# Expert loop: gate and up products as one run of 512-column matmuls, with the slot transposes behind it

## The chip, the cores and the metric

The kernel runs on one core of a Trainium2 chip. The metric is device time in microseconds (us) of one execution, the median of several. The engines named below are PE (TensorE, matmuls), PEld (PE's weight loads, which overlap matmuls), DVE (VectorE), ACT (ScalarE), POOL (GpSimd) and SP (SyncE, which issues the big DMA loads).

## The reference, cut to what matters

Two trunk layers run over 264 tokens (256 of a prompt and 8 samples). Each layer ends in a mixture of 64 experts, of which each token takes 8. In numpy terms one expert layer is:

```python
scores = sigmoid(x @ w_router)                  # x: 264 tokens x 1024
combine = top-8 weights of each token           # 264 x 64, most of it zero
for e in range(64):
    hg = x @ w_gate[e]                          # 1024 -> 256
    hu = x @ w_up[e]                            # 1024 -> 256
    hw = silu(hg) * hu * combine[:, e]
    routed += hw @ w_down[e]                    # 256 -> 1024
```

All data are float32. Nothing outside this loop is touched by the change.

## The kernel before, in words

The 64 experts of a layer are taken two at a time: 32 pairs a layer, 64 in the kernel. For each expert up to 64 chosen tokens are gathered, so a pair fills 128 rows: rows 0 to 63 for the first expert (`e` = 0), 64 to 127 for the second. The two experts' matmuls run side by side in the two column halves of PE's array (`psum[64 * e:64 * e + 64, ...]`).

Weights stand in `ring`, 12 slots of 1 MB. A pair uses six: two gate, two up, two down. The slots of one pair are `s0` to `s0 + 5` (gate `s0`, `s0 + 1`; up `s0 + 2`, `s0 + 3`; down `s0 + 4`, `s0 + 5`), so the ring holds two pairs. SP refills a slot when the counter `unit_used` says that PE is done with it; `eload` says that a slot's load has landed.

Each engine has its program written out by hand, in order, and waits on counters. For one pair (four of them stand in the loop's body, 8 turns a layer):

- PE, from line 1105: the gate product (`product(0)`, 16 matmuls of 256 columns into bank 0), three small transposes (`slots()`, which turn the choice of tokens for the pair after next), the up product (`product(1)`, 16 of 256 columns into bank 1), then the *back* products: 8 matmuls of 264 columns, which send the results of the pair before to their tokens, one per tile `c` of the model width. They go round three PSUM banks, so tile `c` waits until DVE has added tile `c - 3` (`cb_add`). Then two transposes of the hidden values (`ht`), eight of the gathered rows for the next pair (`rows_in`), and the down product (8 matmuls of 512 columns).
- ACT, from line 1414: `gsil` = silu of bank 0, then `slot_tokens`, which copies the turned slots to `selT`; then copies of `ht`, of the rows, and of half of the down result.
- DVE, from line 1898: `choose`, `take_weights`, then `take_slots` (lines 1872 to 1876: waits for `selT` of this turn, makes row numbers for a gather), then the weighting that makes `ghid` (line 1910: silu times up times the token's weight), then `add_back` (line 1887), eight additions into `yacc` that free the banks of the back products; at the end a copy of the other half of the down result.
- POOL gathers rows for the pair after next once `take_slots` has their numbers.

Of the kernel before, what the change touches and what calls it, by code (L numbers as in the profile page):

```python
# [17 lines left out]
ALU = mybir.AluOpType  # L18
# [3 lines left out]
P = 128  # L22
# [147 lines left out]
def build(nc, ins, outs):  # L170
# [12 lines left out]
    with ExitStack() as ctx:  # L183
# [507 lines left out]
        def _(pe):  # L691
            def mm(out, lhsT, rhs, start=True, stop=True):
                return nc.tensor.matmul(out, lhsT, rhs, start=start, stop=stop)  # L693

            def tr(out, in_):
                return nc.tensor.transpose(out, in_, ident[0:in_.shape[0], 0:in_.shape[0]])  # L696
# [325 lines left out]
            def moe(l):  # L1022
# [76 lines left out]
                with pe.Fori(first, end) as r:  # L1099

                    pe.wait_ge(S["gat_a"], r * GAT_R + 16)
                    pe.wait_ge(S["selT_sb"], r * SEL_R + 2)
                    rows_in(xg[0], r * CB_R + BACK0)
                    with pe.Fori(0, NTURN) as i:
                        for b in range(EBODY):
                            done1 = r * NPAIR + i * EBODY + (b + 1)
                            nb = (b + 1) % 2
                            s0 = eslot((b % 2) * PU)

                            def arrived_units(kind):  # L1110
                                for e in range(2):
                                    pe.wait_ge(eload[s0 + 2 * kind + e], r * (RU // ESLOTS * 16) + i * 32 + 16 * (b // 2 + 1))

                            def product(kind):
                                arrived_units(kind)
                                for c in range(DT):
                                    for e in range(2):
                                        x = mm(psum[64 * e:64 * e + 64, kind, 0:DE], xgT[:, c, 64 * e:64 * e + 64],
                                               ring[:, s0 + 2 * kind + e, c * DE:(c + 1) * DE], c == 0, c == DT - 1)
                                        if c == DT - 1:  # L1120
                                            x.then_inc(S["unit_used"], 1)

                            pe.wait_ge(S["xt_sb"], r * XT_R + i * 8 + (2 * b + 2))
                            pe.wait_ge(S["gsil"], done1 - 1 + ONE)
                            product(0)

                            pe.wait_ge(S["sel"], r * SEL_R + i * EBODY + (b + 3))
                            slots()

                            pe.wait_ge(S["ghid"], done1 - 1 + ONE)  # L1130
                            product(1)

                            pe.wait_ge(S["os_a"], done1 - 1 + ONE)
                            pe.wait_ge(S["os_b"], done1 - 1 + ONE)
                            for c in range(DT):
                                pe.wait_ge(S["cb_add"], r * CB_R + i * 32 + (8 * b + max(c - 2, 0)) + BACK0)
                                mm(psum[:, back_bank(c), 0:T], gout_tiles[:, c], selT[(b + 3) % 4]).then_inc(S["cb_mm"], 1)

                            pe.wait_ge(S["ghid"], done1 + ONE)
                            for j in range(2):  # L1140
                                last = tr(psum[:, 0, (2 + j) * P:(3 + j) * P], ghid[:, j])
                            last.then_inc(S["ht_mm"], 1)

                            pe.wait_ge(S["gat_" + "ab"[nb]], r * GAT_R + i * 32 + 16 * ((b + 1) // 2 + 1))
                            pe.wait_ge(S["selT_sb"], r * SEL_R + i * EBODY + (b + 3))
                            rows_in(xg[nb], r * CB_R + i * 32 + (8 * b + 6) + BACK0)

                            pe.wait_ge(S["ht_sb"], done1 + ONE)
                            arrived_units(2)
                            for n in range(2):  # L1150
                                for j in range(2):
                                    for e in range(2):
                                        x = mm(psum[64 * e:64 * e + 64, 2 + n, :], ghT[:, j, 64 * e:64 * e + 64],
                                               ring[:, s0 + 4 + e, j * D + n * 512:j * D + n * 512 + 512], j == 0, j == 1)
                                        if n == 1 and j == 1:
                                            x.then_inc(S["unit_used"], 1)

                    pe.wait_ge(S["gat_b"], (r + 1) * GAT_R)
                    pe.wait_ge(S["os_a"], (r + 1) * NPAIR + ONE)
                    pe.wait_ge(S["os_b"], (r + 1) * NPAIR + ONE)  # L1160
                    for c in range(DT):
                        pe.wait_ge(S["cb_add"], r * CB_R + (DT * NPAIR + max(c - 2, 0)) + BACK0)
                        mm(psum[:, back_bank(c), 0:T], gout_tiles[:, c], selT[3]).then_inc(S["cb_mm"], 1)
                    pe.wait_ge(S["xt_sb"], (r + 1) * XT_R)
                    with pe.If(r + 1 < end):
                        first_slots(r + 1, 0)
                        first_slots(r + 1, 1)
# [94 lines left out]
        def _(act):  # L1262
# [111 lines left out]
            def moe(l):  # L1374
# [35 lines left out]
                with act.Fori(first, end) as r:  # L1410
                    act.wait_ge(S["unit_used"], r * RU + ONE)
                    rows_in(r * XT_R)
                    with act.Fori(0, NTURN) as i:
                        for b in range(EBODY):
                            done1 = r * NPAIR + i * EBODY + (b + 1)
                            used0 = r * RU + i * (EBODY * PU) + b * PU
                            act.wait_ge(S["unit_used"], used0 + 2 + ONE)
                            act.wait_ge(S["ghid"], done1 - 1 + ONE)
                            f(gsil, psum[:, 0, 0:DE], ACT.Silu).then_inc(S["gsil"], 1)
                            act.wait_ge(S["slot_tr"], r * SEL_R + i * EBODY + (b + 3))  # L1420
                            slot_tokens((b + 2) % 4)
                            act.wait_ge(S["ht_mm"], done1)
                            act.wait_ge(S["unit_used"], used0 + 4 + ONE)
                            f(ghT, psum[:, 0, 2 * P:4 * P].rearrange("p (j s) -> p j s", j=2), ACT.Copy).then_inc(S["ht_sb"], 1)
                            rows_in(r * XT_R + i * 8 + (2 * b + 2))
                            act.wait_ge(S["unit_used"], used0 + 6 + ONE)
                            f(gout_tiles[:, :, 0:64], psum[:, 2, :].rearrange("p (d c) -> p c d", c=DT), ACT.Copy).then_inc(S["os_a"], 1)
                    with act.If(r + 1 < end):
                        for j in range(2):
                            act.wait_ge(S["slot_tr"], (r + 1) * SEL_R + (j + 1))  # L1430
                            slot_tokens(j)
# [42 lines left out]
        def _(dve):  # L1474
# [331 lines left out]
            def moe(l):  # L1806
# [91 lines left out]
                with dve.Fori(first, end) as r:  # L1898
                    with dve.Fori(0, NTURN) as i:
                        for b in range(EBODY):  # L1900
                            done1 = r * NPAIR + i * EBODY + (b + 1)
                            used0 = r * RU + i * (EBODY * PU) + b * PU
                            choose(i * 8 + (2 * b + 4))
                            take_weights(b, i * 8 + 2 * b, r * XT_R + i * 8 + (2 * b + 2))
                            take_slots((b + 2) % 4, r * SEL_R + i * EBODY + (b + 3))

                            dve.wait_ge(S["gsil"], done1 + ONE)
                            dve.wait_ge(S["wt_set"], done1 + ONE)
                            dve.wait_ge(S["unit_used"], used0 + 4 + ONE)
                            V.scalar_tensor_tensor(ghid.rearrange("p j f -> p f j"), gsil.rearrange("p (f j) -> p f j", j=2), wt[:, b:b + 1], psum[:, 1, 0:DE].rearrange("p (f j) -> p f j", j=2), ALU.mult, ALU.mult).then_inc(S["ghid"], 1)  # L1910
                            dve.wait_ge(S["cb_add"], r * CB_R + i * 32 + 8 * b + BACK0)
                            add_back(r * CB_R + i * 32 + 8 * b)
                            dve.wait_ge(S["unit_used"], used0 + 6 + ONE)
                            V.tensor_copy(gout_tiles[:, :, 64:128], psum[:, 3, :].rearrange("p (d c) -> p c d", c=DT)).then_inc(S["os_b"], 1)  # L1914
# [90 lines left out]
```

## Time and profile before

| | us |
|---|---|
| median of 3 runs | 1551.16 |
| lowest, highest run | 1548.31, 1555.3 |
| the profiled execution, its span from first to last instruction | 1551.6 |

The profile is one execution. It says for each engine when each instruction ran, and what ended the idle time before it. The two expert loops run from about 334 to 848 us and from about 985 to 1500 us and take two thirds of the span; the page gives PE as busy for 95% of all of it. [...] Starts of instructions are measured; the ends of matmuls are modelled, so the working below goes from start to start.

### The profile page before, as it was taken

The page shows a single profiled execution, that of the slowest core. Times are in us where ns is not written, and L with a number is a line of the kernel's source. Part 1 is how long each engine was busy: PE and PEld are TensorE (multiplying, and loading weights), DVE is VectorE, ACT ScalarE, POOL GpSimd, SP SyncE. Part 2 cuts the span into 40 slices and gives each one's busy share as a digit, 9 for nine tenths or more (in the row PEclk, how much of TensorE's full clock was granted, in tenths as well). Part 3 has the DMA queues.
Part 4 walks back from the last instruction along what each step waited for, and adds up shares of the span by engine and source line. Part 5 has one row for each costly group of instructions (what it writes and reads, how often), then busy time and mean ns, then how long its engine had stood idle before and what let it go on. Part 6 is the DMA issues. An engine that isn't in the chain of part 4 may idle for free. (4 is left out here: it accounts for less than half of the span.)

```text
span 1551.6 us, 29339 instructions
## 1 busy us (share of the span) xinstructions
PE 1472.9 (95%) x11071; PEld 982.9 (63%) x11071; DVE 626.2 (40%) x1628; ACT 299.1 (19%) x624; POOL 116.3 (7%) x122
## 2 busy tenths in 40 slices
PE   5999889989999999999998999799999999999996
PEld 2767777556666666666665688666666666666664
DVE  2038573723334343433335233733433334343434
ACT  0013112311111111111113221321111111111112
POOL 0000143000000000000000000100000000000000
PEclk8999798999999999999999999899999999999998
DMA  9996524779999999999993871389999999999971
GB/s 390 362 366 272 178 55 182 285 299 404 409 420 420 410 417 412 412 415 410 418 401 144 329 296 44 120 338 400 419 415 418 419 411 413 417 414 417 413 294 29
DMA packets 81361, 523.24 MB, mean 337 GB/s; under 512 B 14213, under 2 KB 14341, under 8 KB 21019
## 3 DMA queue, kind: packets, MB, share of 16 engines
q1 hardware_dynamic: 68587, 495.84, 78.6%
q0 software_dynamic: 12720, 26.63, 5.1%
q8 instruction: 40, 0.66, 0.2%
q14 instruction: 14, 0.11, 0.0%
HBM read 537.18 MB, written 4.74 MB: 349 GB/s over the span
## 5 line engine op out<-in xcount | busy, mean ns | idle before, releaser
L693 PE MATMUL psum<-ring,arena 128*64 128x256 f32 (+2 forms) x5552 | 706.7, 412 | 4.3 <-ACT arena L1264 2.3
L693 PEld LDWEIGHTS psum<-ring,arena 128*64 128x64 f32 (+1 forms) x5552 | 369.8, 139 | 297.8 <-issue 160.9
L1264 ACT ACTIVATE arena<-psum 128x256 f32<-128x256 f32 (+4 forms) x464 | 210.4, 489 | 1024.2 <-PE psum L693 529.0
L693 PE MATMUL psum<-arena 128*128 128x264 f32 (+2 forms) x1840 | 285.5, 324 | 4.1 <-DVE arena L1720 2.1
L693 PEld LDWEIGHTS psum<-arena 128*128 128x128 f32 (+1 forms) x1840 | 225.1, 171 | 62.7 <-issue 28.4
L1887 DVE TENSOR_TENSOR arena<-arena,psum 128x264 f32<-128x264 f32 x528 | 226.6, 429 | 9.3 <-PE psum L693 2.0
L693 PE MATMUL psum<-hT,ring 128*128 128x264 f32 x928 | 215.8, 390 | 6.2 <-DVE hT L1587 2.7
L693 PEld LDWEIGHTS psum<-hT,ring 128*128 128x128 f32 x928 | 176.4, 192 | 48.3 <-issue 19.9
L1914 DVE COPY arena<-psum 128x512 f32<-128x512 f32 x64 | 44.3, 692 | 274.1 <-PE psum L693 274.1
L654 POOL DMA_INDIRECT arena<-h_rows,slot_idx x68 | 67.6, 995 | 972.7 <-DVE slot_idx L1876 916.6
L696 PE MATMUL psum<-K,arena 128*128 128x128 f32 (+4 forms) x961 | 125.6, 270 | 7.3 <-DMA arena<-h_rows,slot_idx 5.4
L696 PEld LDWEIGHTS psum<-K,arena 128*128 128x128 f32 (+4 forms) x961 | 105.5, 139 | 42.2 <-issue 30.9
L1910 DVE SCALAR_TENSOR_TENSOR arena<-arena,psum 128x256 f32<-128x256 f32 x64 | 42.7, 667 | 163.9 <-PE psum L693 163.9
L1873 DVE CUSTOM_DVE_ANT_0 arena<-arena,K 128x264 f32<-128x264 f32 x68 | 29.4, 433 | 196.7 <-ACT arena L1264 196.7
L693 PE MATMUL psum<-arena,ring 64*64 64x64 f32 (+2 forms) x576 | 61.2, 293 | 10.4 <-issue 4.5
L693 PE MATMUL psum<-ring,cT 128*32 128x512 f32 x384 | 54.3, 683 | 14.8 <-DMA ring<-in_w_mod 14.8
L693 PEld LDWEIGHTS psum<-arena,ring 64*64 64x64 f32 (+1 forms) x576 | 52.1, 181 | 17.6 <-issue 8.3
L1868 DVE TENSOR_TENSOR arena<-K,arena 88x384 f32<-88x384 f32 x68 | 37.1, 545 | 10.7 <-ACT arena L1264 8.3
L693 PEld LDWEIGHTS psum<-ring,cT 128*32 128x32 f32 x384 | 10.9, 121 | 42.6 <-issue 30.6
L693 PE MATMUL psum<-arena,K 128*32 128x66 f32 (+2 forms) x348 | 27.6, 294 | 8.3 <-ACT arena L1264 8.2
L1264 ACT ACTIVATE ring<-psum 128x264 f32<-128x264 f32 (+3 forms) x24 | 13.2, 566 | 92.3 <-PE psum L693 80.8
L693 PEld LDWEIGHTS psum<-arena,K 128*32 128x32 f32 (+2 forms) x348 | 19.3, 141 | 17.1 <-ACT arena L1264 13.8
(210 smaller groups left out, 478.8 us busy)
## 6 DMA issues: line engine op xcount, KB each, us to landing
ring<-in_moe_w_gate SPq DMA_DIRECT2D x128, 1024.0 KB, 11.4
ring<-in_moe_w_up SPq DMA_DIRECT2D x128, 1024.0 KB, 12.6
ring<-in_moe_w_down SPq DMA_DIRECT2D x128, 1024.0 KB, 9.5
ring<-in_w_mod SPq DMA_DIRECT2D x48, 1024.0 KB, 9.0
ring<-in_ab_w_in SPq DMA_DIRECT2D x13, 1024.0 KB, 7.8
ring<-in_gm_w_in SPq DMA_DIRECT2D x8, 1024.0 KB, 8.6
ring<-in_ab_w_out SPq DMA_DIRECT2D x4, 1024.0 KB, 5.7
ring<-in_gm_w_out SPq DMA_DIRECT2D x4, 1024.0 KB, 6.9
```

Of the source, the lines that this page charges most:

```text
L654: pool.indirect_dma_start(xg[jj % 2], None, h_rows[l], bass.IndirectOffsetOnAxis(slot_idx[:, jj:jj + 1], 0), bounds_check=T - 1, oob_is_er ...
L693: return nc.tensor.matmul(out, lhsT, rhs, start=start, stop=stop)
L696: return nc.tensor.transpose(out, in_, ident[0:in_.shape[0], 0:in_.shape[0]])
L1264: return nc.scalar.activation(out, in_, func, **kw)
L1868: V.tensor_tensor(slotsel[0:TR], iota, over(p, CAP), ALU.is_equal).then_inc(S["sel"], 1)
L1873: V.tensor_tensor_reduce(sel_tok, selT[jj], K[:, C_IOTA:C_IOTA + T], 1.0, float(NO_ROW), ALU.mult, ALU.add, idxf[:, jj:jj + 1]).then_inc(S ...
L1887: V.tensor_tensor(yacc[:, c, :], yacc[:, c, :], psum[:, back_bank(c), 0:T], ALU.add).then_inc(S["cb_add"], 1)
L1910: V.scalar_tensor_tensor(ghid.rearrange("p j f -> p f j"), gsil.rearrange("p (f j) -> p f j", j=2), wt[:, b:b + 1], psum[:, 1, 0:DE].rearr ...
L1914: V.tensor_copy(gout_tiles[:, :, 64:128], psum[:, 3, :].rearrange("p (d c) -> p c d", c=DT)).then_inc(S["os_b"], 1)
```

## The change: what it does

Gate and up become one run of 16 matmuls. Each takes as its moving operand 256 columns of a gate slot and 256 of the up slot two further on in the ring (`s0 + e : s0 + e + 3 : 2`) and writes 512 columns, a whole row of bank 0: gate in columns 0 to 255, up in 256 to 511. The run waits for all four slots at its start and releases all four at its end (`then_inc(..., 4)` on the last matmul). The slot transposes come behind the run instead of between the products. The `ht` transposes move to bank 1. ACT's silu waits for the count of four slots instead of two; DVE's weighting reads up from bank 0.

```diff
-                            def product(kind):
-                                arrived_units(kind)
+                            def gate_and_up():
+                                arrived_units(0)
+                                arrived_units(1)
                                 for c in range(DT):
                                     for e in range(2):
-                                        x = mm(psum[64 * e:64 * e + 64, kind, 0:DE], xgT[:, c, 64 * e:64 * e + 64],
-                                               ring[:, s0 + 2 * kind + e, c * DE:(c + 1) * DE], c == 0, c == DT - 1)
-                                        if c == DT - 1:
-                                            x.then_inc(S["unit_used"], 1)
+                                        x = mm(psum[64 * e:64 * e + 64, 0, :], xgT[:, c, 64 * e:64 * e + 64],
+                                               ring[:, s0 + e:s0 + e + 3:2, c * DE:(c + 1) * DE], c == 0, c == DT - 1)
+                                x.then_inc(S["unit_used"], 4)
 
                             pe.wait_ge(S["xt_sb"], r * XT_R + i * 8 + (2 * b + 2))
                             pe.wait_ge(S["gsil"], done1 - 1 + ONE)
-                            product(0)
+                            pe.wait_ge(S["ghid"], done1 - 1 + ONE)
+                            gate_and_up()
 
                             pe.wait_ge(S["sel"], r * SEL_R + i * EBODY + (b + 3))
                             slots()
-
-                            pe.wait_ge(S["ghid"], done1 - 1 + ONE)
-                            product(1)
...
-                                last = tr(psum[:, 0, (2 + j) * P:(3 + j) * P], ghid[:, j])
+                                last = tr(psum[:, 1, j * P:(j + 1) * P], ghid[:, j])
...
-                            act.wait_ge(S["unit_used"], used0 + 2 + ONE)
+                            act.wait_ge(S["unit_used"], used0 + 4 + ONE)
                             act.wait_ge(S["ghid"], done1 - 1 + ONE)
                             f(gsil, psum[:, 0, 0:DE], ACT.Silu).then_inc(S["gsil"], 1)
                             act.wait_ge(S["slot_tr"], r * SEL_R + i * EBODY + (b + 3))
                             slot_tokens((b + 2) % 4)
                             act.wait_ge(S["ht_mm"], done1)
-                            act.wait_ge(S["unit_used"], used0 + 4 + ONE)
-                            f(ghT, psum[:, 0, 2 * P:4 * P].rearrange("p (j s) -> p j s", j=2), ACT.Copy).then_inc(S["ht_sb"], 1)
+                            f(ghT, psum[:, 1, 0:2 * P].rearrange("p (j s) -> p j s", j=2), ACT.Copy).then_inc(S["ht_sb"], 1)
```

PE's instructions for the second pair of the loop's body, before (`L1127` is the register step of the wait ahead of `slots()`, `L1136` that ahead of the back products; source matmuls are counted here, not PE's instructions):

```order
L693 MATMUL psum<-ring,arena 64x256 [waits eload0,eload1,gsil,xt_sb]
L693 MATMUL psum<-ring,arena 64x256 x15
L1127 REGISTER_ALU
L696 MATMUL psum<-K,arena 128x88 [waits sel]
L696 MATMUL psum<-K,arena 128x88 x2
L693 MATMUL psum<-ring,arena 64x256 [waits eload3,eload2,ghid]
L693 MATMUL psum<-ring,arena 64x256 x15
L1136 REGISTER_ALU [waits os_b,os_a]
L693 MATMUL psum<-arena 128x264 [waits cb_add] x3
```

The same place on PE in the changed kernel:

```order
L693 MATMUL psum<-ring,arena 64x512 [waits eload1,eload0,eload2,ghid,eload3,gsil,xt_sb]
L693 MATMUL psum<-ring,arena 64x512 x15
L1128 REGISTER_ALU
L696 MATMUL psum<-K,arena 128x88 [waits sel]
L696 MATMUL psum<-K,arena 128x88 x2
L1134 REGISTER_ALU [waits os_b,os_a]
L693 MATMUL psum<-arena 128x264 [waits cb_add] x3
```

The two runs of 16 have become one, and the three slot transposes now stand directly ahead of the back products, with nothing between.

DVE's instructions for the second pair in the changed kernel, from `take_slots` (`L1869` to `L1873`) by the weighting (`L1907`) to the first addition of `add_back` (`L1884`):

```order
L1869 REGISTER_ALU
L1870 ISA arena<-arena,K 128x264 [waits selT_sb]
L1870 ISA arena 128x1
L1873 CAST slot_idx<-arena 128x1 [waits idxf]
L1904 REGISTER_ALU
L1906 REGISTER_ALU [waits wt_set,gsil]
L1907 SCALAR_TENSOR_TENSOR arena<-arena,psum 128x128x2 [waits unit_used]
L1908 REGISTER_ALU
L1883 REGISTER_ALU [waits cb_add]
L1884 TENSOR_TENSOR arena<-arena,psum 128x264 [waits cb_mm]
```

In the kernel before the same rows stand there with line numbers three higher (`L1873`, `L1876`, `L1910`, `L1887`): on DVE nothing has moved, but what `selT_sb` waits for now comes after both products.

## Rows read from the trace of the kernel before

**Rows 1.** The page: busy time and share by engine; granted clock in 40 slices.

```profile
PE 1472.9 (95%) x11071; PEld 982.9 (63%) x11071; DVE 626.2 (40%) x1628; ACT 299.1 (19%) x624; POOL 116.3 (7%) x122
...
PEclk8999798999999999999999999899999999999998
```

**Rows 2.** Two pairs: length; PE, PEld, DVE, ACT, POOL busy; PEclk; DMA share; GB/s.

```profile
600.46:632.20 31.74, 31.74 (x221) 19.85 (x218) 11.99 (x32) 5.41 (x12) 1.98 (x2) 1.00 1.01 415
```

**Rows 3.** Timeline of PE in one pair: start us, length us, operation, count.

```profile
600.46 0.60 PE L693 MATMUL psum<-ring,arena 128*64 128x256 f32 x4
...
603.70 0.39 PE L693 MATMUL psum<-ring,arena 128*64 128x256 f32 x2
...
604.01 0.45 PE L696 MATMUL psum<-K,arena 88*128 88x88 f32 x3
...
604.39 3.67 PE L693 MATMUL psum<-ring,arena 128*64 128x256 f32 x32
...
607.68 0.39 PE L693 MATMUL psum<-ring,arena 128*64 128x256 f32 x2
...
608.00 3.83 PE L693 MATMUL psum<-arena 128*128 128x264 f32 x16
...
611.66 1.25 PE L696 MATMUL psum<-K,arena 128*128 128x128 f32 x10
...
612.85 3.65 PE L693 MATMUL psum<-ring,arena 128*64 128x512 f32 x16
...
613.75 1.03 PE L693 MATMUL psum<-ring,arena 128*64 128x512 f32 x4
...
615.47 1.03 PE L693 MATMUL psum<-ring,arena 128*64 128x512 f32 x4
...
616.33 0.60 PE L693 MATMUL psum<-ring,arena 128*64 128x256 f32 x4
```

**Rows 4.** Timeline of DVE: L1910 of the first and last pair of layer 0.

```profile
338.35 0.67 DVE L1910 SCALAR_TENSOR_TENSOR arena<-arena,psum 128x256 f32<-128x256 f32 x1 [2.52 <-PE psum L693]
...
830.32 0.67 DVE L1910 SCALAR_TENSOR_TENSOR arena<-arena,psum 128x256 f32<-128x256 f32 x1 [2.58 <-PE psum L693]
```

**Rows 5.** Timeline of SP: loads issued to the ring in one pair.

```profile
604.26 1.03 SPq L516 DMA_DIRECT2D ring<-in_moe_w_gate  x2
608.09 0.84 SPq L516 DMA_DIRECT2D ring<-in_moe_w_up  x2
616.52 0.84 SPq L516 DMA_DIRECT2D ring<-in_moe_w_down  x2
```

**Rows 6.** DMA issues from 480 to 640 us: KB each, median us to landing.

```profile
ring<-in_moe_w_up SPq DMA_DIRECT2D x21, 1024.0 KB, 13.5
...
ring<-in_moe_w_gate SPq DMA_DIRECT2D x20, 1024.0 KB, 12.7
```

**Rows 7.** Timeline of ACT, DVE and PE weight loads in that pair.

```profile
604.23 0.38 ACT L1264 ACTIVATE arena<-psum 128x256 f32<-128x256 f32 x1 [2.93 <-PE psum L693]
...
604.51 0.39 ACT L1264 ACTIVATE arena<-psum 128x264 f32<-128x264 f32 x1
...
605.41 0.15 DVE L1876 CAST slot_idx<-arena 128x1 uint32<-128x1 f32 x1
...
608.14 0.67 DVE L1910 SCALAR_TENSOR_TENSOR arena<-arena,psum 128x256 f32<-128x256 f32 x1 [2.58 <-PE psum L693]
...
608.75 0.43 DVE L1887 TENSOR_TENSOR arena<-arena,psum 128x264 f32<-128x264 f32 x1
...
609.23 0.19 PEld L693 LDWEIGHTS psum<-arena 128*128 128x128 f32 x1
...
611.86 0.43 DVE L1887 TENSOR_TENSOR arena<-arena,psum 128x264 f32<-128x264 f32 x1
```

**Rows 8.** Two stretches outside the expert loops, same columns as rows 2.

```profile
190.00:230.00 40.00, 35.29 (x1216) 33.83 (x1213) 30.54 (x52) 4.54 (x9) 16.88 (x15) 1.00 0.14 36
...
850.00:900.00 50.00, 46.86 (x280) 32.18 (x277) 13.09 (x38) 11.47 (x26) 1.67 (x2) 0.91 0.88 346
```

More of the change, by code:

```diff
@@ L1909, in moe @@
                             dve.wait_ge(S["unit_used"], used0 + 4 + ONE)
-                            V.scalar_tensor_tensor(ghid.rearrange("p j f -> p f j"), gsil.rearrange("p (f j) -> p f j", j=2), wt[:, b:b + 1], psum[:, 1, 0:DE].rearrange("p (f j) -> p f j", j=2), ALU.mult, ALU.mult).then_inc(S["ghid"], 1)
+                            V.scalar_tensor_tensor(ghid.rearrange("p j f -> p f j"), gsil.rearrange("p (f j) -> p f j", j=2), wt[:, b:b + 1], psum[:, 0, DE:2 * DE].rearrange("p (f j) -> p f j", j=2), ALU.mult, ALU.mult).then_inc(S["ghid"], 1)
                             dve.wait_ge(S["cb_add"], r * CB_R + i * 32 + 8 * b + BACK0)
```

## The prediction, made before the changed kernel ran

> **What bounds the kernel now.** I read the page first: PE is busy for 95% of the span, DVE for 40%, and the clock is at its upper level over nearly all of it [rows 1]. Busy is an average, so I looked at two pairs of the expert loop by themselves: PE has no idle time in 31.74 us, DVE is busy for 11.99, and DMA stands at its full share too, at 415 GB/s [rows 2]. Which of PE and DMA sets the pace is read from the order of events. On PE one pair's pieces follow each other without a break, from the gate product's start at 600.46 to the next one's at 616.33: a pair takes 15.87 us [rows 3]. It takes that every time: the weighting on DVE runs at 338.35 in the first pair of layer 0 and at 830.32 in the 32nd, 491.97 us later, or 31 times 15.87 [rows 4]. A loop paced by DMA would show waits for loads and a jitter. The loads have room: the gate slots freed at 604.26 [rows 5] land 12.7 us later [rows 6], at 617.0, and are used again two pairs after 600.46, at 632.2, so 15 us late would still do. So each microsecond added to PE's sequence in a pair is paid 64 times, and one taken from it is gained 64 times, unless the loads then run out of room.
>
> **The change, part by part.** *The wide matmuls.* The 512-column form stands in the trace as the down product: four steps from 613.75 to 615.47, 0.43 us each. The 256-column form takes 15 steps from 600.46 to 603.70, 0.216 each [rows 3]. Thirty-two steps of 0.216 are 6.91 us; sixteen of 0.43 are 6.88. Width alone is worth 0.03 us a pair.
>
> *The joints.* Before, the back products start 608.00 - 600.46 = 7.54 us after the gate product. After, the last wide step starts at 15 x 0.43 = 6.45; before, the slots started 0.31 after a last step of 0.22 (603.70 to 604.01), that is 0.09 over the pace, so now 0.43 + 0.09 = 0.52 later; and the transposes take 0.38 (604.01 to 604.39) [rows 3]. The back products could start at 6.45 + 0.52 + 0.38 = 7.35, so the joints and the width give 0.19 us a pair. Without other effects this is 64 x 0.19 = 12 us gained.
>
> *The chain behind the moved slots.* Before, slots were turned half a product early: ACT copied them at 604.51 and DVE ended `take_slots` with the cast at 605.41, long before the up product ended at 607.68 plus a step, and DVE stood idle for 2.58 us until it could weight, at 608.14 [rows 3, 7]. After, the same chain begins only when both products are done, and DVE does it in its fixed order ahead of the weighting. I call the last wide step's start L, which is 600.46 + 6.45 = 606.91 on the clock of this pair.
> - Silu started 0.53 us after the gate product's last step (603.70 to 604.23); a step is now 0.21 longer, so it starts at L + 0.74 = 607.65.
> - The copy of the slots started 0.28 after silu (604.51). The other condition gives the same: 0.50 after the slot transposes began (604.01), now 606.91 + 0.52 + 0.50 = 607.93.
> - From that copy's start to the end of the cast is 605.41 + 0.15 - 604.51 = 1.05: 608.98.
> - The weighting follows; I allow 0.05 for its start (an estimate between nothing and the 0.2 that several small gaps would make): 609.03. Its other condition, the end of the products, is met earlier (0.46 after the last step at 607.68, now L + 0.67 = 607.58).
> - The first addition starts 0.61 after the weighting (608.14 to 608.75): 609.64.
> - PE's weight load for back tile 3 came 0.48 after that addition's start (608.75 to 609.23), once the bank was free: now 610.12.
> - From that load PE needs 2.43 us to the hidden values' transposes (609.23 to 611.66). Both engines go at the same pace there, 0.444 us a tile on DVE (608.75 to 611.86 in seven steps), so this stays: 612.55 [rows 3, 7].
>
> Before it was 611.66. A pair takes 0.89 us longer: PE does tiles 0 to 2, stands for about one microsecond in front of tile 3, and then follows DVE. What comes behind (transposes, rows, down) keeps its distances, since ACT is idle by then.
>
> *Costs at nothing.* Gate slots are now released at the end of the whole run. SP issued the down loads 0.62 us after the last down step (615.90, one step after 615.47, to 616.52), so the gate loads go out at L + 0.62 = 607.53 in place of 604.26, 3.3 us later, and the up loads at most about 1.1 us behind them (two gate issues took 1.03) [rows 3, 5]. Landing 13.5 us after that is 622.1; the next use is at 600.46 + 2 x 16.76 = 633.98. The cover is 12 us, and landing would have to take about twice as long before PE waited. The gather for the pair after next leaves some 3.4 us later and is wanted a whole pair on. ACT and DVE do the same work as before; fewer instructions on PE free nothing, since PE never waited for its own queue here.
>
> *A rule against the change.* A stop of a microsecond in each pair could also cost clock. In the trace PE kept the upper level of 2.4 GHz from 190 to 230 us with only 35.29 us busy of 40, and fell to a mean of 0.91 from 850 to 900, around the end of the expert loop [rows 8]; in the changed loop PE would be busy for some 15.8 of 16.8 us, more than in the first of these. The Trainium skill, "TensorE: Matmul & The Clock Gate", section "A second HAM failure mode: psum-queue depth-cycling", tells of a kernel whose short idles between groups of matmuls, one in each iteration, made the clock swing between its levels. By that rule the loop here would lose far more than the stall; the stretch at 190 us speaks against it, so it stands as a rival below.
>
> **The sum.** 64 x 0.89 = 57 us on the profiled span of 1551.6 gives 1608.6; the median of the runs is 0.4 lower than that span, so 1608. The unknown steps: the weighting's start (0 to 0.2 in place of 0.05), and the follow-up after tile 3, which could be shorter by the 0.19 of one weight load [rows 7] if the matmul starts as its load does, or longer by the same if a tile waits for its load as well; and 0.1 either way for the other joints of the chain. A pair then costs between 0.89 - 0.05 - 0.19 - 0.10 = 0.55 and 0.89 + 0.15 + 0.19 + 0.10 = 1.33 us more: 1586 to 1636.
>
> **The rivals.**
> 1. *The stall is hidden and the joints win.* The first addition would have to leave its bank before PE is at tile 3 by itself: 7.35 + 1.23 (608.00 to 609.23) = 609.04 on this clock, against 610.12. It decides if the chain is 1.1 us shorter than my sum, for instance if the copy of the slots did not wait for silu and the cast did not hold the weighting. The program's order on ACT and DVE speaks against it. Time: 1551 - 12 = 1539, down to 1533 if the joint from slots to back products costs nothing as well.
> 2. *A half-hidden stall*, in which the 0.19 of the joints and a shorter chain cancel: within 0.5% of 1551. It needs a chain 0.9 us shorter, with the same evidence against it.
> 3. *The handshake becomes the pace.* Each of tiles 3 to 7 waits for an addition and then for its own weight load, 0.19 each: 5 x 0.19 = 0.95 more a pair, 61 us, 1669. Against it: once late, PE finds the next bank free every 0.444 us, and a tile's two instructions leave time for the next load.
> 4. *The clock swings.* At the mean of 0.91 in rows 8 the two loops, 64 x 16.76 = 1073 us, would take 1073 x 0.09 / 0.91 = 106 us more: about 1715.
> 5. *The loads run dry*, since four are released together and gate and up are both needed at the start. It decides at a landing time of some 25 us instead of 13.5. Against it: a longer pair asks for less bandwidth, 415 x 15.87 / 16.76 = 393 GB/s. Loads late by half a microsecond in each pair would add 32 us: 1640.
>
> **Chances.** My forecast 0.76; rival 1: 0.07; rival 2: 0.05; rival 3: 0.06; rival 4: 0.03; rival 5: 0.03. Half a per cent, 8 us, is about what a measurement of this kernel can tell from no change. Faster by more than that: 0.07. Within it: 0.05. Slower: 0.88. The forecast's bounds, 1586 to 1636, hold nearly all of its 0.76 and part of rivals 3 and 5, about 0.8 together, so they are the range.
>
> **What would show it.** In the profile after: PE's run of 32 wide instructions with steps of 0.43; three slot transposes and at once the back products; DVE's idle time ahead of `take_slots`, waiting for ACT's copy, grown by some 3.4 us a pair, and the 2.58 us ahead of the weighting gone; a gap on PE of about a microsecond ahead of the fourth back tile, released by DVE's addition; a pair of 16.8 us. If back tiles follow each other without a gap, the chain is wrong; if PE waits for loads or its clock falls, rivals 5 or 4 are right; if the gap stands but the pair is longer than 17.1 us, the handshake is dearer than I made it.

## The result and the profile after

The changed kernel takes 1601.68 us (median of 4 runs, 1596.72 to 1604.86) against 1552.32 for the kernel before (4 runs beside it). The ratio is 1.0317, with a 95% interval of 1.0289 to 1.0346: slower by 3.2%, 49 us, against 57 forecast. The profiled execution has a span of 1598.6.

The page answers [rows 1]: PE is busy for a smaller share, the clock is as before.

```profile
PE 1464.9 (92%) x9023; PEld 831.0 (52%) x9023; DVE 605.9 (38%) x1628; ACT 301.6 (19%) x624; POOL 117.1 (7%) x122
...
PEclk8999899999999999999998999899999999999998
```

Two pairs on the same view as [rows 2] take 33.16 us in place of 31.74, and PE now has idle time: it is busy for 31.57 us. The DMA share is 0.99 in place of 1.01 and the rate 394 GB/s in place of 415, so the loads are asked for no more than before.

```profile
612.87:646.03 33.16, 31.57 (x156) 15.17 (x154) 11.39 (x32) 5.50 (x12) 1.98 (x2) 1.00 0.99 394
```

The timeline of PE in one pair answers [rows 3]:

```profile
612.87 0.60 PE L693 MATMUL psum<-ring,arena 128*64 128x512 f32 x2
...
619.31 0.60 PE L693 MATMUL psum<-ring,arena 128*64 128x512 f32 x2
...
619.84 0.45 PE L696 MATMUL psum<-K,arena 88*128 88x88 f32 x3
...
620.13 1.53 PE L693 MATMUL psum<-arena 128*128 128x264 f32 x6
...
622.46 2.49 PE L693 MATMUL psum<-arena 128*128 128x264 f32 x10 [0.79 <-DVE arena L1884]
...
624.78 1.25 PE L696 MATMUL psum<-K,arena 128*128 128x128 f32 x10
...
625.97 3.65 PE L693 MATMUL psum<-ring,arena 128*64 128x512 f32 x16
...
629.45 0.60 PE L693 MATMUL psum<-ring,arena 128*64 128x512 f32 x2
```

The run of wide matmuls goes from 612.87 to its last step at 619.31, 6.44 us for 15 steps, 0.43 each. The slot transposes follow at 619.84 and the back products at once behind them, at 620.13. They stop after three tiles (six instructions: a back matmul of the source stands as two on PE, so the eight tiles are sixteen). Tile 3 starts at 622.46, and the view names who was waited for: DVE's additions, line 1884. From there on nothing is missing, and the next pair begins at 629.45, 16.58 us after this one. All waits of PE that the trace names from 340 to 860 us, the loop of layer 0 (us in total, times, longest):

```profile
PE psum L693 <- DVE arena L1884: 27.2, 32, 1.0
```

That is one stop in each of the 32 pairs, always for DVE's additions and never for a load.

ACT, DVE and PE's weight loads in the same pair, as in [rows 7]:

```profile
620.03 0.38 ACT L1262 ACTIVATE arena<-psum 128x256 f32<-128x256 f32 x1 [6.32 <-PE psum L693]
...
620.75 0.43 DVE L1870 CUSTOM_DVE_ANT_0 arena<-arena,K 128x264 f32<-128x264 f32 x1 [6.26 <-ACT arena L1262]
...
621.23 0.15 DVE L1873 CAST slot_idx<-arena 128x1 uint32<-128x1 f32 x1
...
621.48 0.66 DVE L1907 SCALAR_TENSOR_TENSOR arena<-arena,psum 128x256 f32<-128x256 f32 x1
...
621.98 0.42 DVE L1884 TENSOR_TENSOR arena<-arena,psum 128x264 f32<-128x264 f32 x1
...
622.45 0.19 PEld L693 LDWEIGHTS psum<-arena 128*128 128x128 f32 x1 [1.21 <-DVE arena L1884]
```

DVE stands for 6.26 us in front of `take_slots` (621.23 is its last instruction), where it stood for 2.85 before, and the weighting starts 0.25 behind the cast, at 621.48, without an idle time of its own, where it had 2.58 before [rows 7]. That reserve is gone: DVE now idles ahead of `take_slots`, and whatever comes behind is late. The first addition follows at 621.98, and PE's weight load for tile 3 at 622.45, as soon as that addition has freed the bank; it had waited 1.21 us. The same `take_slots` in the kernel before:

```profile
604.93 0.43 DVE L1873 CUSTOM_DVE_ANT_0 arena<-arena,K 128x264 f32<-128x264 f32 x1 [2.85 <-ACT arena L1264]
```

The idle time ahead of it has grown by 3.41 us, where the forecast had 3.4.

The pairs are not all alike, as they were before, when each took 15.87 us [rows 4]. Weightings of three pairs in a row, with the cast of the middle one:

```profile
588.10 0.66 DVE L1907 SCALAR_TENSOR_TENSOR arena<-arena,psum 128x256 f32<-128x256 f32 x1
...
604.48 0.15 DVE L1873 CAST slot_idx<-arena 128x1 uint32<-128x1 f32 x1
...
604.90 0.66 DVE L1907 SCALAR_TENSOR_TENSOR arena<-arena,psum 128x256 f32<-128x256 f32 x1 [0.27 <-issue]
...
638.06 0.66 DVE L1907 SCALAR_TENSOR_TENSOR arena<-arena,psum 128x256 f32<-128x256 f32 x1
```

From 588.10 to 604.90 is 16.80, from there to 621.48 (above) and on to 638.06 16.58 each. Every fourth pair, the first of a turn of the loop, is 0.22 longer, and 0.17 of that lies between cast and weighting: 0.42 there instead of 0.25 (604.48 to 604.90). The mean is 16.64, 0.77 more than 15.87, and 64 x 0.77 = 49 us, the whole difference. Layer 1 goes like layer 0: from its first weighting to its 32nd pass 515.46 us, where layer 0 has 515.45. (In the kernel before, the weightings of layer 1 stand from 1025.73 to 1517.70, so its loop starts at about 1021 us and not at 985.)

### The profile page after: what moved, and what is told of

It reads as the page before. It is cut to its first block and busy times, and to the rows that moved or that the text cites. A ratio compares the mean times of both kernels' runs of the same rounds, so it can differ in the third digit from the quotient of the medians.

```text
span 1598.6 us, 25195 instructions
## 1 busy us (share of the span) xinstructions
PE 1464.9 (92%) x9023; PEld 831.0 (52%) x9023; DVE 605.9 (38%) x1628; ACT 301.6 (19%) x624; POOL 117.1 (7%) x122
## 5 line engine op out<-in xcount | busy, mean ns | idle before, releaser
L693 PE MATMUL psum<-ring,arena 128*64 128x512 f32 (+1 forms) x3504 | 688.2, 551 | 4.6 <-ACT arena L1262 2.7
L693 PEld LDWEIGHTS psum<-ring,arena 128*64 128x64 f32 (+1 forms) x3504 | 227.1, 139 | 417.7 <-issue 415.6
L693 PE MATMUL psum<-arena 128*128 128x264 f32 (+2 forms) x1840 | 297.4, 323 | 58.6 <-DVE arena L1884 54.4
L693 PEld LDWEIGHTS psum<-arena 128*128 128x128 f32 (+1 forms) x1840 | 219.6, 169 | 114.5 <-DVE arena L1884 81.0
L1884 DVE TENSOR_TENSOR arena<-arena,psum 128x264 f32<-128x264 f32 x528 | 214.0, 425 | 14.7 <-PE psum L693 2.0
L1907 DVE SCALAR_TENSOR_TENSOR arena<-arena,psum 128x256 f32<-128x256 f32 x64 | 42.1, 658 | 9.2 <-issue 4.3
```

The lines of the kernel that those rows point to most:

```text
L1884: V.tensor_tensor(yacc[:, c, :], yacc[:, c, :], psum[:, back_bank(c), 0:T], ALU.add).then_inc(S["cb_add"], 1)
```

## The experiments

Three theories stood at the start. Theory 1, the prediction's: on DVE the weighting stands behind `take_slots`, whose input now comes late. Theory 2: silu and weighting can only begin once both products are done. Theory 3: the loads, released four together and needed four together. Each ratio below is against the kernel before, run beside it on the same chip.

**e1: the weighting first.** In the changed kernel, `take_slots` goes behind `add_back` on DVE; `e4` does the same to the kernel before.

```diff
-                            take_slots((b + 2) % 4, r * SEL_R + i * EBODY + (b + 3))
...
                             add_back(r * CB_R + i * 32 + 8 * b)
+                            take_slots((b + 2) % 4, r * SEL_R + i * EBODY + (b + 3))
```

> The changed kernel with take_slots put behind add_back on DVE, so that the weighting no longer stands behind it. Theory 1 (the loss is the weighting's place behind take_slots, whose slots now come late): the weighting starts about 1.2 us after the last wide step in place of 2.2, back tile 3 waits 0.2 us at most, a pair takes 15.6 us, the kernel about 1536 (1534 to 1545), faster than before the change. Theory 2 (the loss is that silu and weighting can only begin when both products are done): most of the loss stays, 1585 to 1602. Theory 3 (the loss is in the loads, released four together and needed together): no change from the changed kernel, about 1601.

Measured: 1540.5 us, ratio 0.991 (0.989 to 0.9931). One pair in its timeline, PE, then DVE:

```profile
606.33 0.45 PE L696 MATMUL psum<-K,arena 88*128 88x88 f32 x3
...
606.61 3.89 PE L693 MATMUL psum<-arena 128*128 128x264 f32 x16
...
607.03 0.67 DVE L1906 SCALAR_TENSOR_TENSOR arena<-arena,psum 128x256 f32<-128x256 f32 x1 [6.05 <-ACT arena L1262]
...
607.53 3.43 DVE L1884 TENSOR_TENSOR arena<-arena,psum 128x264 f32<-128x264 f32 x8
...
608.01 2.08 PEld L693 LDWEIGHTS psum<-arena 128*128 128x128 f32 x10 [0.28 <-DVE arena L1884]
...
610.88 0.43 DVE L1870 CUSTOM_DVE_ANT_0 arena<-arena,K 128x264 f32<-128x264 f32 x1
```

The weighting now waits for silu alone, the sixteen back instructions run nearly through (3.89 us; only tile 3's weight load still waits 0.28 for DVE), and `take_slots` comes at 610.88, when only POOL's gather for the pair after next needs it. Undoing the order on one engine turns 49 us lost into 14 gained, with the wide matmuls, the moved slots and the common release all kept.

> Control: the kernel before with take_slots behind add_back on DVE, nothing else. Theory 1: DVE stood idle 2.6 us ahead of the weighting there, so the order is worth nothing by itself: 1552 within 5. Theories 2 and 3: the same. If it gains by itself, what run e1 gains is not the cure of the change.

Measured: 1552.34, ratio 0.999 (0.998 to 1.0001). By itself the order is worth nothing; it matters only since the slots are late.

**e2: the slots' place alone.** The kernel before, with `slots()` and its wait behind `product(1)`; two narrow products and their own releases.

```diff
-                            pe.wait_ge(S["sel"], r * SEL_R + i * EBODY + (b + 3))
-                            slots()
-
                             pe.wait_ge(S["ghid"], done1 - 1 + ONE)
                             product(1)
 
+                            pe.wait_ge(S["sel"], r * SEL_R + i * EBODY + (b + 3))
+                            slots()
+
```

> The kernel before with one part of the change alone: the slot transposes behind the up product; the two narrow products, their waits and their releases stay. Theory 1: a pair takes about 0.75 us more, the kernel about 1600. Theory 2: silu is as early as it was, so 1545 to 1553. Theory 3: releases are as they were, so about 1552.

Measured: 1603.33, ratio 1.0312 (1.0287 to 1.0337), as slow as the whole change. PE, ACT and DVE of one pair (the first of a turn):

```profile
606.66 0.45 PE L696 MATMUL psum<-K,arena 88*128 88x88 f32 x3
...
606.95 1.53 PE L693 MATMUL psum<-arena 128*128 128x264 f32 x6
...
609.44 2.49 PE L693 MATMUL psum<-arena 128*128 128x264 f32 x10 [0.96 <-DVE arena L1887]
...
603.50 0.38 ACT L1264 ACTIVATE arena<-psum 128x256 f32<-128x256 f32 x1 [3.00 <-PE psum L693]
...
608.04 0.15 DVE L1876 CAST slot_idx<-arena 128x1 uint32<-128x1 f32 x1
...
608.47 0.66 DVE L1910 SCALAR_TENSOR_TENSOR arena<-arena,psum 128x256 f32<-128x256 f32 x1 [0.27 <-issue]
```

Silu is early, at 603.50, and still PE stops for 0.96 us in front of tile 3, since the cast ends `take_slots` only at 608.19 and the weighting starts behind it. The loss of the change is this one part of it.

**e3: the common release alone.** The kernel before, with four slots released at the end of the up product.

```diff
-                                        if c == DT - 1:
-                                            x.then_inc(S["unit_used"], 1)
+                                if kind == 0:
+                                    x.then_inc(S["wkv_tr"], 1)
+                                else:
+                                    x.then_inc(S["unit_used"], 4)
...
-                            act.wait_ge(S["unit_used"], used0 + 2 + ONE)
+                            act.wait_ge(S["wkv_tr"], done1 + 1)
```

> The kernel before with another part alone: the four slots of gate and up are released together at the end of the up product; ACT learns of the gate product's end by another counter. Theory 1 and theory 2: the loads have 12 us of room, no change, 1552 within 5. Theory 3: 1575 to 1602.

Measured: 1553.52, ratio 0.9999 (0.9988 to 1.001). Theory 3 loses its half on the release. Its other half, the need for all four loads at the start, is kept in e1, which gains, and PE's list of waits above has no load in it. So theory 3 falls. In the changed kernel the loads leave and land like this (SP's timeline, then the DMA issues from 480 to 640 us, as in [rows 5, 6]):

```profile
620.10 0.92 SPq L516 DMA_DIRECT2D ring<-in_moe_w_gate  x2
...
621.20 1.09 SPq L516 DMA_DIRECT2D ring<-in_moe_w_up  x2
...
ring<-in_moe_w_gate SPq DMA_DIRECT2D x20, 1024.0 KB, 7.7
...
ring<-in_moe_w_up SPq DMA_DIRECT2D x20, 1024.0 KB, 12.4
```

The four go out between 620.10 and 622.29 and land in 7.7 and 12.4 us, no later than before.

**e6, e9, e10: a dose on DVE.** In the changed kernel, work that nobody reads is put into `take_slots`: three copies of one column ahead of the cast (e6), or four (e9) or two (e10) products of 192 columns behind the wait for the slots.

```diff
                     dve.wait_ge(S["selT_sb"], count)
+                    for o in (cmp1, cmp2, selm, rep):
+                        V.tensor_tensor(o.rearrange("p t e -> p (t e)"), selT[jj][:, 0:192], K[:, C_IOTA:C_IOTA + 192], ALU.mult)
                     V.tensor_tensor_reduce(sel_tok, selT[jj], K[:, C_IOTA:C_IOTA + T], 1.0, float(NO_ROW),
```

> The changed kernel with three more copies of one column each on DVE in take_slots, ahead of the weighting; what they write is never read. Theory 1 (every microsecond on DVE between the slots and the weighting is paid in each pair): three times 0.15 us by the 64 x 1 copies of the trace, 0.46 us a pair, 29 us: about 1631. Rival (the pair is held by something else, loads or the products, and the chain has room): 1602, no change from the changed kernel.

Measured: 1600.16, ratio 1.0301 (1.0279 to 1.0323): no change, where theory 1 as I had put it asked for 29 us. DVE in that run:

```profile
620.90 0.27 DVE L1874 COPY arena<-arena 128x1 f32<-128x1 f32 x3
...
621.09 0.14 DVE L1875 CAST slot_idx<-arena 128x1 uint32<-128x1 f32 x1
...
621.16 0.66 DVE L1909 SCALAR_TENSOR_TENSOR arena<-arena,psum 128x256 f32<-128x256 f32 x1
```

Three copies and the cast follow each other at 0.06 us, not 0.15, so the dose was 0.19; and the weighting starts 0.07 behind the cast's start in place of 0.25. So the 0.25 was no work of the cast, and the copies lay beside whatever fills it. Most likely that is DVE's getting through the register steps and waits ahead of the weighting; no run shows this by itself. The dose was too small to tell the theories apart.

> The changed kernel with four products of 192 columns on DVE put ahead of take_slots' own first instruction, behind its wait for the slots; what they write is never read. A larger dose than run e6, whose copies took 0.06 us each and lay beside the 0.25 us in which DVE's sequencer prepares the weighting. Theory 1 (the chain from the slots to the weighting is paid in full): at 0.26 to 0.33 us each, as the additions of 264 columns follow each other where nothing holds them, 1.0 to 1.3 us a pair, 67 to 85 us: 1667 to 1686. Rival (a pair is held by something else and the chain has room): 1602.

Measured: 1712.67, ratio 1.1028 (1.1008 to 1.1047), far more than expected. Two weightings of neighbouring pairs, the four products, and two stretches with their length, PE's busy time, granted clock, DMA share and GB/s:

```profile
597.36 0.66 DVE L1909 SCALAR_TENSOR_TENSOR arena<-arena,psum 128x256 f32<-128x256 f32 x1
...
613.20 1.16 DVE L1871 TENSOR_TENSOR arena<-arena,K 128x192 f32<-128x192 f32 x4 [6.25 <-ACT arena L1262]
...
614.29 0.42 DVE L1872 CUSTOM_DVE_ANT_0 arena<-arena,K 128x264 f32<-128x264 f32 x1
...
615.01 0.66 DVE L1909 SCALAR_TENSOR_TENSOR arena<-arena,psum 128x256 f32<-128x256 f32 x1
...
416.00:419.00 3.00, 3.00 (x10) 0.50 1.00 421
...
334.00:848.00 514.00, 460.11 (x2164) 0.97 0.89 356
```

The products follow each other at 0.27 us (the next instruction starts at 614.29). A pair takes 615.01 - 597.36 = 17.65, or 1.07 more than 16.58: four times 0.27, paid in full. Over 64 pairs that is 68 us; 1712.67 - 1601.68 = 111 were measured. Most of the rest goes with the clock: from 416 to 419 us it is granted at half, and from 334 to 848 us the mean is 0.97. The stretch at half lies in the first of the following two steps from one weighting to the next (same columns), and the second has the clock in full:

```profile
413.68:433.01 19.33, 17.46 (x77) 0.91 0.84 334
433.01:450.66 17.65, 15.78 (x77) 1.00 0.93 377
```

It takes 19.33 us, 1.68 more, and all of that is PE's busy time. Of the 62 steps within the two loops, 23 are longer by as much, each with a mean clock of 0.91; the other 39 have 1.00. 23 x 1.68 = 39 us. With 62 x 1.07 = 66 that makes 105 of the 111; the other 6 lie ahead of the first weighting (2.4) and between the two loops (3.5). This is rival 4 of the prediction, but at a longer stop of PE in each pair than the change makes.

> Half the dose of run e9: two products of 192 columns on DVE ahead of take_slots in the changed kernel, never read. In e9 each of them took 0.27 us of a pair. Theory 1: 2 x 0.27 x 64 = 34 us over the changed kernel, 1636 within 4, if PE's clock stays at its upper level; if it falls now and then as in e9, up to 1675. Rival (a pair is held by something else, and e9 lost its time to the clock alone): 1602 with a steady clock.

Measured: 1635.9, ratio 1.0531 (1.0507 to 1.0554), which is 34 us over the changed kernel, and in the loop the clock stays up:

```profile
334.00:848.00 514.00, 472.22 (x2306) 1.00 0.97 379
```

Two products of 0.27 in 64 pairs are 34.6 us: again paid in full, and nothing besides. So the chain from the slots to the weighting has no room, and in these runs PE's clock bears a stop that is 0.54 us longer than the changed kernel's.

> Run e1 with the same three copies in take_slots, which there stands behind add_back. Theory 1: DVE idles there until the down product ends, so they cost nothing: 1540 within 5. If DVE's work as such were the price, 1569.

Measured: 1540.18, ratio 0.9915 (0.9891 to 0.994). It agrees with theory 1, but after e6 it says little, since the copies were nearly free in front of the weighting too.

**e5: slots between back tiles 2 and 3.** Run e1 with `slots()` inside the loop over back tiles, behind `c == 2`.

> Run e1 with the slot transposes moved once more, between back tiles 2 and 3, where run e1 still stands 0.03 to 0.2 us waiting for the first addition. Theory 1: the transposes fill that wait, a pair takes 15.55 to 15.65 us, the kernel 1533 to 1540. A rival (PE's pieces alone set the pace now, the wait in e1 is already nothing): the same as e1, 1540 within 3; if the later slots hold up anything else, slower than e1.

Measured: 1542.49, ratio 0.9926 (0.9906 to 0.9946), no better than e1. I had counted a wait as room to be filled. DVE's additions and PE's weight loads behind the moved transposes:

```profile
606.93 3.44 DVE L1884 TENSOR_TENSOR arena<-arena,psum 128x264 f32<-128x264 f32 x8
...
607.41 2.08 PEld L693 LDWEIGHTS psum<-arena 128*128 128x128 f32 x10
```

Tile 3's weight load comes 0.48 behind the first addition, as in e1 (607.53 to 608.01), and weighting follows weighting at the same 15.65 us (15.82 into the first pair of a turn) in both runs. It is the chain from the wide run's end by silu, weighting and first addition that sets the start of tile 3; what PE does in the meantime does not move it.

**e8, e11, e12: what is left of theory 2.** e8 is e2 with `take_slots` behind `add_back`, so it is e1 with narrow products and their own releases. e11 adds the common release of e3; e12 lets silu wait for both products:

```diff
-                            act.wait_ge(S["unit_used"], used0 + 2 + ONE)
+                            act.wait_ge(S["unit_used"], used0 + 4 + ONE)
```

> Run e2 (two narrow products with their own releases, slots behind them) with take_slots behind add_back, as in e1. Differs from e1 by the wide matmuls and the common release alone. By the width's 0.03 to 0.05 us a pair: 1541 to 1545, so the gain of e1 is that of the slots' new place. Rival (the width is what gains): 1550 or more.

Measured: 1533.36, ratio 0.9872 (0.9851 to 0.9894). This beats the kernel before by 1.3% and is faster than e1, which I had not expected. ACT, DVE and PE of one pair:

```profile
598.11 0.38 ACT L1264 ACTIVATE arena<-psum 128x256 f32<-128x256 f32 x1 [2.94 <-PE psum L693]
...
601.49 0.67 DVE L1909 SCALAR_TENSOR_TENSOR arena<-arena,psum 128x256 f32<-128x256 f32 x1 [5.53 <-PE psum L693]
...
602.31 3.55 DVE L1887 TENSOR_TENSOR arena<-arena,psum 128x264 f32<-128x264 f32 x8 [0.15 <-PE psum L693]
...
601.63 3.76 PE L693 MATMUL psum<-arena 128*128 128x264 f32 x16
```

Silu is done under the up product (598.11), the weighting starts with the products' end, DVE's first addition waits for PE and not the other way, and the sixteen back instructions take 3.76 us.

> Run e8 with the common release of gate and up slots at the end of the up product (ACT learns of the gate product's end by another counter, so silu stays early). If the common release costs nothing at this faster pace either, as in run e3: 1533 within 3. If e8 is faster than e1 because of its earlier releases: 1540.

Measured: 1533.68, ratio 0.9859 (0.9837 to 0.9882): the common release costs nothing at this pace either.

> Run e8 with silu waiting for both products, as it must in the wide form; nothing else. If e8 is faster than e1 because silu is done under the up product there: a pair waits again in front of back tile 3, about 1541 (1538 to 1546). If it is the narrow form as such or the releases: 1533.

Measured: 1546.05, ratio 0.9947 (0.993 to 0.9964), 13 us over e8 and at the edge of what I gave. The weighting and PE's back instructions, whose row is longer than in e8:

```profile
607.83 0.66 DVE L1909 SCALAR_TENSOR_TENSOR arena<-arena,psum 128x256 f32<-128x256 f32 x1 [6.11 <-ACT arena L1264]
...
607.39 3.91 PE L693 MATMUL psum<-arena 128*128 128x264 f32 x16
```

So theory 2 is true too, as the smaller cost that theory 1 covers up. In the changed kernel it shows nothing, because the chain through `take_slots` ends later than silu in any case (e2, with silu early, is as slow). Once `take_slots` is out of the way, the late silu costs 13 us, of which the wide form gives back about 5 (e12 against e1: 5.5 by the times, 4 by the mean pairs of 15.75 and 15.69 us). So even with the weighting first, the wide form stays some 6 to 7 us behind the narrow one (e1 against e8).

## Why the prediction was right, step by step

- **What bounds the kernel:** PE's sequence in a pair, with loads that have room. e3 and e11 move the releases and change nothing. Confirmed.
- **The width:** 16 steps of 0.43 came as forecast. Its worth was put at 0.03 us a pair, 2 us in all; e1 against e12 gives 4 to 5.5 us for the wide form as a whole (width, joint and the release, which e11 finds free). Small, as said, but two to three times the forecast, and no run says what the rest is.
- **The joints:** 0.19 forecast. e8, where nothing stalls, has the slots' new place without the width; a pair takes 15.56 there, 0.31 less, and 64 x 0.31 = 20 us. In the changed kernel the back products start 7.26 us after the wide run's start (612.87 to 620.13), 0.28 sooner than before, where 7.35 was forecast: behind the slot transposes they start after 0.29 (619.84 to 620.13), and I had allowed 0.38. Undersized, but hidden in the changed kernel, whose stop in front of tile 3 swallows it.
- **The chain:** each station, counted from the last wide step at 619.31, against the forecast: silu 0.72 (0.74), end of the cast 2.07 (2.07), weighting 2.17 (2.12), first addition 2.67 (2.73), tile 3's load 3.14 (3.21), `ht` 5.47 (5.64).
- **The step that was off:** "Both engines go at the same pace there, 0.444 us a tile on DVE". That was PE's pace. In [rows 7] the first addition comes 0.61 behind the weighting, most likely because it waits for PE, as e8's row says of the same place (0.15 <-PE); with three banks full it comes after 0.50, the next two at 0.34 and 0.33 (to 622.32 and 622.65), and from tile 3's load to `ht` pass 2.33 us in place of 2.43. A pair costs 0.71 more, not 0.89; every fourth costs 0.93, since DVE needs longer there to get from the cast to the weighting, which the forecast, made from a pair in the middle of a turn, left out. The mean, 0.77, gives 49 us for 57. The two misses go opposite ways, so in part it is luck that the sum came out this near.
- **Costs at nothing:** held. The gate loads leave 0.79 after the last wide step (0.62 forecast) and the up loads 1.10 behind them (1.1), and PE waits for neither. The rivals: 1 and 2 did not come, 3 did not (the handshake is quicker than thought), 5 did not. Rival 4 did not come at this length of stop, with the granted clock at 1.00 over the two pairs and no pair longer than 16.80; e9 shows that it comes at a longer one. The Trainium skill, "TensorE: Matmul & The Clock Gate", section "A second HAM failure mode: psum-queue depth-cycling", tells of a kernel in which frequent short idles of PE between groups of matmuls make the clock go back and forth between its two levels. The trace of e9 agrees with it (1.00 and 0.50); in the changed kernel, with a stop of 0.79 us in each pair, nothing of the kind shows.

## What to carry to other kernels

An engine's idle time ahead of an instruction is also room for what stands in front of that instruction. Before moving a producer later, look at who takes its output, what stands behind that on the same engine, and how much idle time is there: here DVE had 2.58 us in front of the weighting, and the move took all of them and 0.77 us of every pair besides. When such a move is good for the engine that paces the kernel, move the consumer as well: a change of one line on DVE turned the loss into a gain, and the plainest version, narrow products with the slots behind them and the weighting first, was the best at 1533.36 us, with e11, its like with the common release, equal to it.

## What the runs showed of the hardware

- Three one-column copies in front of the cast on DVE, 0.06 us apart, cost a pair nothing: the weighting started 0.74 us behind the start of `take_slots` with them (e6, 620.42 to 621.16) and 0.73 without (620.75 to 621.48).
- PE's clock stayed at its upper level, 2.4 GHz, with a stop in each pair that makes it 16.64 us long (the changed kernel, mean) or two products longer, 16.64 + 0.54 = 17.18 (e10), and fell to 1.2 GHz for short stretches with four, when a pair was 17.65 (e9). There 23 of 62 steps from pair to pair took 1.68 us longer, at a mean clock of 0.91.
- Moving the three slot transposes from between the two runs that use the array in halves to directly ahead of the back products, which use all of it, saves 0.31 us a pair (15.87 to 15.56 in e8; the other order on DVE, which e8 has too, is worth nothing by itself in e4).
